# Reordering the opening of a two-block transformer kernel: x chunks between weight units, two row tiles per unit, products on zeros ahead

### Which function is being tuned?

```python
def rmsnorm(x, g):
    xf = x.astype(jnp.float32)
    y = xf * lax.rsqrt(jnp.mean(xf * xf, axis=-1, keepdims=True) + RMS_EPS)
    return (y * g.astype(jnp.float32)).astype(x.dtype)

def swiglu(h, w_gate, w_up, w_down):
    return (jax.nn.silu(h @ w_gate) * (h @ w_up)) @ w_down

# first_block begins with
x = x + 0.5 * swiglu(rmsnorm(x, norm_ffn1[l]), w_ffn1_gate[l], w_ffn1_up[l], w_ffn1_down[l])
```

### What does the change do?

The x chunks are taken in the order 0, 2, 1, 3 (both row tiles' first half, then both second halves). Chunk 0 is loaded ahead of the weights, chunk 2 from the other issuing engine, and chunks 1 and 3 between unit 1 and unit 2. TensorE uses units 0 and 1 for both row tiles as soon as they are there, transposes the last two chunks in between, and then takes units 2 and 3 for tile 0 and for tile 1. ScalarE squares x between the split of unit 1 and the third chunk, and unit 5 is split only after the first silu. Sixteen matmuls on zeros stand ahead: nine before the first transpose, seven before the first real product. Four of the small row loads are issued by ScalarE instead of GpSimd.

```diff
+            def x_load(c):
+                sp.dma_start(x_chunk(c), x_rows(c)).then_inc(sem(f"x_in{c}"), 16)
...
                     load_gu((base + j) % RING, wg, wu, j, slice(0, HID))
+                    if first and j == 1:
+                        x_load(1)
+                        x_load(3)
...
-            for c in range(2):
-                sp.dma_start(x_chunk(c), x_rows(c)).then_inc(sem(f"x_in{c}"), 16)
-
+            sp.dma_start(rows_a[0:8, :], t["norm_ffn1"].rearrange("a (k p) -> (a k) p", p=P)
+                         ).then_inc(sem("gain0_in"), 16)
+            x_load(0)
...
+            def opening():
+
+                for m, j in ((0, 0), (1, 0), (0, 1), (1, 1), (0, 2), (0, 3), (1, 2), (1, 3)):
+                    if j % 2 == 0:
+                        pe.wait_ge(sem("xlo_done"), 2 * (j // 2) + m + 1)
+                    if m == 0:
+                        pe.wait_ge(*lo_ready(j + 1))
+                    wh = whi[:, j * UNIT:(j + 1) * UNIT].rearrange("p (k n) -> p k n", k=2)
+                    wl = wlo[:, j * UNIT:(j + 1) * UNIT].rearrange("p (k n) -> p k n", k=2)
+                    for kk in range(2):
+                        k = 2 * j + kk
+                        last = three(bank[m][:, :], xT(xhi, k, m), xT(xlo, k, m), wh[:, kk, :], wl[:, kk, :],
+                                     k == 0, k == 7)
+                    if m == 1:
+                        last.then_inc(sem("w_used"), 1)
+                    elif j == 3:
+                        last.then_inc(sem("tile0_full"), 1)
+                    if (m, j) == (1, 0):
+                        norm_chunk(0, 2)
+                    if (m, j) == (1, 1):
+                        norm_chunk(0, 3)
...
-                tile_passes(base, (0, 1), ready=(0, 8)[f], nrm=(None, 2)[f])
                 if f == 0:
+                    opening()
                     columns()
+                else:
+                    tile_passes(base, (0, 1), ready=8, nrm=2)
...
+            zeros = sg[:, 0:256].bitcast(BF16)
+
+            def warm(n):
+
+                for _ in range(n):
+                    pe.matmul(bank[0][:, :], zeros[:, 0:P], zeros[:, 0:512], start=True, stop=True)
+
+            pe.wait_ge(sem("warm_in"), 1)
+            warm(9)
             pe.wait_ge(sem("con_in"), 16)
             pe.wait_ge(sem("gain0_in"), 16)
             pe.transpose(bank[4][:, 0:8], rows_a[0:8, :], ident[0:8, 0:8]).then_inc(sem("gain0_full"), 1)
-            for c in range(4):
+            for c in range(2):
                 norm_chunk(0, c)
+            warm(7)
             ffn(0, U_FFN1)
...
                 act.activation(sg[:, 0:HID], bank[0][:, 0:HID], ACT.Silu, scale=sm(RSTD)).then_inc(sem("silu_done"), 1)
+                if f == 0:
+                    split(5)
                 split(base + RING)
...
-            act.dma_start(rows_a[0:8, :], t["norm_ffn1"].rearrange("a (k p) -> (a k) p", p=P)
-                          ).then_inc(sem("gain0_in"), 16)
-            for c in (2, 3):
-                act.dma_start(x_chunk(c), x_rows(c)).then_inc(sem(f"x_in{c}"), 16)
-            norm_hi(0, (0, 1))
+            act.dma_start(x_chunk(2), x_rows(2)).then_inc(sem("x_in2"), 16)
+            for to, r0, nr, src in row_loads[:4]:
+                act.dma_start(to[r0:r0 + nr, :], src).then_inc(sem("rows_act"), 16)
+            norm_hi(0, (0,))
             split(0)
+            norm_hi(0, (1,))
+            split(1)
+            for m in range(M):
+                for c in (2 * m, 2 * m + 1):
+                    act.wait_ge(sem(f"x_in{c}"), 16)
+                squares(0, x, (m,))
             norm_hi(0, (2,))
-            split(1)
+            split(2)
             norm_hi(0, (3,))
-            for v in range(2, RING):
-                split(v)
-            stats(0, x)
+            split(3)
+            roots(0)
+            split(4)
...
-            for c in range(3):
+            for c in range(2):
                 scaled(0, R_GAIN, c)
             split(0)
+            split(1)
+            scaled(0, R_GAIN, 2)
+            means(0)
+            split(2)
             scaled(0, R_GAIN, 3)
-            for v in range(1, RING):
-                split(v)
+            split(3)
+            split(4)
```

More of the change, by code:

```diff
@@ L387, in program @@
         NX_BASE = {1: 0, 2: 4, 3: 8, 4: 16, 5: 20}
+        X_ORDER = (0, 2, 1, 3)
         block = ctx.enter_context(nc.Block())
@@ L762, in norm_chunk @@
             def norm_chunk(n, c):
-                m, h = divmod(c, 2)
+                m, h = divmod(X_ORDER[c] if n == 0 else c, 2)
                 if n == 0:
-                    pe.wait_ge(sem(f"x_in{c}"), 16)
+                    pe.wait_ge(sem(f"x_in{X_ORDER[c]}"), 16)
                 else:
@@ L801, in columns @@
             def columns():
-                pe.wait_ge(sem("rows_in"), 16 * ROW_LOADS)
+                pe.wait_ge(sem("rows_in"), 16 * (ROW_LOADS - 4))
+                pe.wait_ge(sem("rows_act"), 16 * 4)
                 pe.wait_ge(sem("gain0_done"), 1)
@@ L1331, in norm_hi @@
                     act.wait_ge(sem("xg_done"), 4 * n + c + 1)
-                    act.activation(chunk_T(xhi, c), chunk_T(xg, c), ACT.Copy).then_inc(sem("xhi_done"), 1)
+                    at = X_ORDER[c] if n == 0 else c
+                    act.activation(chunk_T(xhi, at), chunk_T(xg, at), ACT.Copy).then_inc(sem("xhi_done"), 1)
             def squares(n, src, tiles=range(M)):
@@ L1878, in scaled @@
                 dve.wait_ge(sem("nt_full"), 4 * n + c + 1)
-                g = cols_a[:, gain + 4 * (c % 2):gain + 4 * (c % 2) + 4].unsqueeze(2).to_broadcast([P, 4, P])
-                dve.tensor_tensor(chunk_T(xg, c), bank4(norm_bank(n, c)), g, ALU.mult).then_inc(sem("xg_done"), 1)
+                at = X_ORDER[c] if n == 0 else c
+                g = cols_a[:, gain + 4 * (at % 2):gain + 4 * (at % 2) + 4].unsqueeze(2).to_broadcast([P, 4, P])
+                dve.tensor_tensor(chunk_T(xg, at), bank4(norm_bank(n, c)), g, ALU.mult).then_inc(sem("xg_done"), 1)
             def norm_x(n, gain, update):
@@ L1888, in norm_x, with means @@
                 scaled(n, gain, 3)
-            def rstd(n):
+            def means(n):
                 dve.wait_ge(sem("ss_done"), 2 * n + 2)
@@ L1895, in rstd @@
                 dve.reciprocal(sm(MS, 2), sm(MS, 2)).then_inc(sem("ms_done"), 1)
+            def rstd(n):
+                means(n)
                 dve.wait_ge(sem("rstd_done"), n + 1)
@@ L2044, in add_proj @@
                 return update
+            dve.memset(sg[:, 0:256], 0.0).then_inc(sem("warm_in"), 1)
             dve.memset(av(TABX, [16], 32, 1), MASKED).then_inc(sem("tabx"), 1)
@@ L2074, in chain @@
                 dve.wait_ge(sem(name), n)
-            rstd(0)
+            dve.wait_ge(sem("rstd_done"), 1)
             g0 = cols_a[:, R_GAMMA:R_GAMMA + 16].rearrange("p (z l h) -> p z l h", z=2, l=2)
@@ L2755, in lo @@
                     pool.wait_ge(sem("xhi_done"), 4 * n + c + 1)
-                    pool.tensor_tensor(chunk_T(xlo, c), chunk_T(xg, c), chunk_T(xhi, c).bitcast(F32), ALU.subtract
+                    at = X_ORDER[c] if n == 0 else c
+                    pool.tensor_tensor(chunk_T(xlo, at), chunk_T(xg, at), chunk_T(xhi, at).bitcast(F32), ALU.subtract
                                        ).then_inc(sem("xlo_done"), 1)
-            for to, r0, nr, src in row_loads:
+            for to, r0, nr, src in row_loads[4:]:
                 pool.dma_start(to[r0:r0 + nr, :], src).then_inc(sem("rows_in"), 16)
```

### Where does the old version spend its time?

The page is one execution under the profiler, slowest core; times in us unless marked ns, Lnnn a source line. Parts: engine busy times, 40 slices in busy tenths (PEclk is TensorE's granted clock), DMA queues, the critical chain, the costliest instruction groups (busy, mean ns, idle before and its releaser), DMA issues.

```text
span 909.1 us, 14851 instructions
## 1 busy us (share of the span) xinstructions
PE 885.2 (97%) x5193; PEld 744.1 (82%) x5193; DVE 573.6 (63%) x874; ACT 479.8 (53%) x723; POOL 129.5 (14%) x111
## 2 busy tenths in 40 slices
PE   6999999999999999999999999999999999999996
PEld 5788888888677888888888878778889899999975
DVE  5655555566666556655555567889676767667665
ACT  6544444446365556544444466666646454454464
POOL 6120000010154302000000022572011000000020
PEclk9999999999999999999999999999999999999998
DMA  9796666544663325756565537452256655655511
GB/s 315 225 266 201 204 200 196 175 143 162 208 203 122 94 83 154 226 185 187 184 194 195 185 107 240 142 161 95 80 176 197 198 194 164 202 190 168 195 55 46
DMA packets 122026, 157.23 MB, mean 173 GB/s; under 512 B 10047, under 2 KB 83011, under 8 KB 121984
## 3 DMA queue, kind: packets, MB, share of 16 engines
q1 hardware_dynamic: 119648, 151.65, 52.7%
q0 software_dynamic: 1888, 4.42, 2.0%
q10 hardware_dynamic: 448, 0.59, 0.2%
HBM read 155.56 MB, written 1.07 MB: 172 GB/s over the span
## 4 chain that ended last, share of the span: by engine, by line
PE 90%; DVE 4%; ACT 3%; DMA 2%; issue 1%; SPq 0%; DVEq 0%; ACTq 0%
PE bank L504 23%; PE bank L506 23%; PE bank L505 22%; PE bank L537 4%; PE bank L536 4%; PE bank L535 4%; PE bank L618 1%; PE bank L773 1%; PE bank L959 1%; DMA w_raw<-in_w_in 1%; DMA w_raw<-in_w_ffn_up 1%; PE bank L969 1%; DVE w_lo L1866 1%; DVE w_lo L1873 1%; ACT w_hi L1317 0%
## 5 line engine op out<-in xcount | busy, mean ns | idle before, releaser
L1873 DVE TENSOR_TENSOR w_lo<-w_raw,w_hi 128x1024 fp32r<-128x1024 f32 x180 | 220.2, 1224 | 175.9 <-ACT w_hi L1326 175.9
L1326 ACT ACTIVATE w_hi<-w_raw 128x1024 fp32r<-128x1024 f32 x180 | 190.2, 1058 | 207.3 <-PE bank L506 172.4
L504 PE MATMUL bank<-w_hi,x_hi 128*128 128x512 f32 (+1 forms) x688 | 276.5, 402 | 4.6 <-DVE w_lo L1866 1.9
L506 PE MATMUL bank<-w_hi,x_lo 128*128 128x512 f32 (+1 forms) x688 | 268.1, 390 | 0.0
L505 PE MATMUL bank<-w_lo,x_hi 128*128 128x512 f32 (+1 forms) x688 | 267.6, 389 | 0.0
L504 PEld LDWEIGHTS bank<-w_hi,x_hi 128*128 128x128 f32 x688 | 129.9, 189 | 35.0 <-issue 8.6
L506 PEld LDWEIGHTS bank<-w_hi,x_lo 128*128 128x128 f32 x688 | 129.7, 189 | 27.7
L505 PEld LDWEIGHTS bank<-w_lo,x_hi 128*128 128x128 f32 x688 | 130.1, 189 | 23.8
L1866 DVE TENSOR_TENSOR w_lo<-w_raw,w_hi 128x1024 fp32r<-128x1024 f32 x84 | 105.2, 1272 | 45.0 <-ACT w_hi L1317 44.8
L1317 ACT ACTIVATE w_hi<-w_raw 128x1024 fp32r<-128x1024 f32 x100 | 103.6, 1055 | 49.9 <-PE bank L506 37.2
L504 PE MATMUL bank<-w_hi,h_hi 128*128 128x512 f32 x272 | 107.6, 396 | 1.0 <-DVE h_lo L1983 0.5
(11 more groups left out here) (310 smaller groups left out, 884.0 us busy)
## 6 DMA issues: line engine op xcount, KB each, us to landing
w_raw<-in_w_ffn_gate SPq DMA_DIRECT2D x132, 256.0 KB, 2.9
w_raw<-in_w_ffn_up SPq DMA_DIRECT2D x132, 256.0 KB, 3.1
w_raw<-in_w_ffn_down SPq DMA_DIRECT2D x132, 256.0 KB, 3.0
w_raw<-in_w_in SPq DMA_DIRECT2D x104, 256.0 KB, 3.1
w_raw<-in_w_out SPq DMA_DIRECT2D x32, 256.0 KB, 3.4
w_raw<-in_w_ple_gate SPq DMA_DIRECT2D x16, 256.0 KB, 3.4
arena<-bias_rows POOLq DMA_DIRECT2D x8, 256.0 KB, 4.6
w_raw<-in_cmp_w_k SPq DMA_DIRECT2D x8, 256.0 KB, 3.6
```

The source lines that it names most:

```text
L504: pe.matmul(out_, hi, wh, start=start, stop=False)
L506: return pe.matmul(out_, lo, wh, start=False, stop=stop)
L1326: act.activation(whi[:, slot * UNIT:(slot + 1) * UNIT], raw[:, slot * UNIT:(slot + 1) * UNIT], ACT.Copy).then_inc(sem("hi_done"), 1)
L1873: dve.tensor_tensor(wlo[:, s_], raw[:, s_], whi[:, s_].bitcast(F32), ALU.subtract).then_inc(sem("lo_done"), 1)
```

### How long did it take before?

| what | value |
|---|---|
| time, median of 3 | 910.19 us |
| profiled execution, its own time | 910.88 us |
| its span in the trace | 909.1 us |
| TensorE busy (PE) | 885.2 us, 97% |
| VectorE busy (DVE) | 573.6 us, 63% |
| ScalarE busy (ACT) | 479.8 us, 53% |
| low part of one weight unit (L1866), mean | 1272 ns |
| first 40th of the span (22.7 us), PE busy | 6 tenths |

### What did the forecast say?

TensorE, 97% busy, was taken as the bound. A 3 us gain, eaten by some 3.3 us of waits, left the opening about 0.6 us later, plus up to 1 us before the bias product: 911.0 us, range 908.4 to 912.9.

### What happened to the run time?

About level: a run takes 0.23% more time than it did.

The changed kernel takes 911.98 us, median of 20 executions (911.09 to 915.68), against 910.34 us for the kernel before (20 executions, 909.51 to 911.74). The ratio is 1.0023, 95% interval 1.0015 to 1.0031: a little slower. The opening is here the 48 gate and up products on units 0 to 3; in the timeline it ends where the first matmul on `con,arena` starts.

The account below looks back on a forecast made before the run.

Parts of the forecast that it names:

- The serial chain: Opening, behind the fourth group: late x chunks delay the splits; unit 2 near 17.7, unit 3 near 21.4, waits some 3.3 us.
- the strongest rival: Opening: both waits shorter than summed, 1.5 us of the 3 remain, 908 us; faster by over 0.2% had chance 0.2.
- The first product: Start of the opening: unit 0 split one 0.63 us activation earlier, first product near 10.6 instead of 11.44.
- that saves twelve times 0.2, 2.4 us. Alone this would be 3 us.: First twelve products: zeros bring 0.23 us instead of 0.43, saving 2.4 us; 3 us with the earlier start.
- the forecast end of 25.5: End of the opening: three groups of six, 4.1 us, after unit 3 is ready near 21.4.
- the forecast of 0.6: End of the opening: about 0.6 us later than the 24.94 of the kernel before.
- The extra microsecond before the bias product: After the opening: units 4 to 9 and column copies come later on ScalarE and VectorE, adding up to 1 us.

### Why was the prediction right in its outline and missed two terms?

The main cause: in the new order the splits of weight units 2 and 3 stand behind the last two x chunks in the in-order queues of ScalarE and VectorE, and TensorE runs dry twice, 0.80 and 1.99 us. With only those splits moved ahead of the x chunks the kernel took 911.13 us against 910.85 (ratio 1.0003, 0.9993 to 1.0013), where the change itself has 1.0023 (1.0015 to 1.0031); both waits for weight units were gone and the opening, the 48 gate and up products on units 0 to 3, ended at 23.92 instead of 27.74 us.

- **The time.** Forecast was 911.0 us, most likely within 0.2% of before, in a range of 908.4 to 912.9, with a chance of 0.27 for slower by more than 0.2%; measured 911.98 us against 910.34, 0.23% slower. The forecast lay on the right side and about 1 us low.
- **The serial chain was right.** The prediction followed the third x chunk through transpose, gain product and high part to the split of unit 2, and the fourth chunk in the same way to the split of unit 3. Its sum gave unit 2 ready near 17.7, unit 3 near 21.4, and waits of some 3.3 us; the trace has 18.15, 21.85 and 2.79 us of waits. So the strongest rival, waits much shorter than summed and a time of 908 us, did not come. The chain could be read before the change from the durations of four short operations (0.69, 0.63, 1.06 and 1.3 to 1.7 us) and from their order in the queues. With the order alone, without products on zeros (the added matmuls that only keep TensorE busy), the kernel took 914.61 us against 910.85: the order costs 4.2 us at the end of the opening.
- **The first product came near its forecast partly by luck.** Forecast was 10.6, one activation of 0.63 us earlier, since ScalarE splits unit 0 after one x chunk rather than two; the trace has 10.90. But the first chunk's high part began at 7.69 instead of 7.00 us, so the split of unit 0 began only 0.26 earlier (8.23 against 8.49); the other 0.25 came from its low part, which took 1.46 us instead of 1.71. With the order alone the first product started at 11.34, 0.10 us earlier than before.
- **A step that failed: "that saves twelve times 0.2, 2.4 us. Alone this would be 3 us."** It took the faster pace as gained in full whatever the order. In the old order the products on zeros alone ended the opening 0.58 us earlier and the kernel took 910.23 us against 910.85 (ratio 0.9996, 0.9987 to 1.0005): at 0.23 us a product TensorE overtakes the splits of units 1 and 2 and waits. The old opening was limited almost as much by VectorE and ScalarE as by the slow products. In the new order, for which the sum was made, the saving does come: the opening ends at 29.14 without the zeros and near 26.2 with them where the clock stays up (27.74 less the 1.6 of the fall), so the forecast end of 25.5 does not suffer from this step.
- **The term that was missing: the clock falls again.** In the first trace of the change some eight products ran at 0.43 us from 23 to 26 us, with a granted clock of 0.72 and 0.50 in those stages, after TensorE had been idle for 1.99 us; a second trace shows 16 slow products, eight of them soon after an idle 2.10 us ahead of unit 0. Each such fall costs about 1.6 us. The 1.2 us that remain without it are twice the forecast of 0.6. A kernel with zeros in every gap of the opening kept the clock at 1.00 there in its trace and still ended the opening 0.9 us later than before, so the fall comes on top of the waits and is not the cause.
- **The extra microsecond before the bias product**, forecast for column copies and units that come later, did not show in the change: the bias product came 2.85 us later, the opening 2.80. It showed when the waits were taken away: the opening ended 1.02 us earlier than before and the bias product started 0.52 us later, after waits of 0.43 us for gate values and 0.36 us for column copies. The last x chunk reached ScalarE so late that its first silu started 1.16 us later than before. By this trace that limit on ScalarE and VectorE takes back what the mended order gains.
- **Only estimated:** the share of the falls. Sorted by their granted clock, eleven of twenty executions of the change have the 0.997 of traces without a fall and a median of 911.54 us, so some 1.2 of the 1.6 us are there without one. Even the fastest of the twenty (911.09) is slower than the fastest of the kernel before (909.51). Executions of the change spread over 4.6 us, of the kernel before over 2.2, and products on zeros in the gaps did not narrow that; where the falls come in executions without a trace stays open.

### What carries over to other kernels?

When transfers and TensorE work are interleaved more finely, write down for every engine the order of its queue and follow one late item through all of them: an operation whose inputs are long there must not stand behind one that waits for a late input. A faster TensorE pace is worth only what the engines that feed it can follow, so price it by the next wait that it uncovers. Gaps in TensorE's work can cost twice, once as the wait and once as slow products behind it.

### What was not expected of the hardware?

In the kernel before, the products from 11.44 to 16.7 us ran at 0.43 us while the granted clock of that stretch reads 1.00; stages with later falls, with the same 0.43 us, read 0.50 to 0.93. The slow start of this kernel has to be read from the durations of its matmuls.

After gaps of 2.0 to 2.1 us the pace fell in both traces of the change, some 0.6 to 1.5 us after TensorE had begun again, for some eight products. Not every such gap did it: the first trace of the change has 2.10 us idle ahead of unit 0 too, and no fall after it, and with the order alone gaps of 0.82 and 1.98 us were followed by none. The Trainium skill, page "TensorE: Matmul & The Clock Gate", Part 1, says that the slow state is the default and activity releases it, and that the number of slow matmuls at the start varies between runs of one kernel. The traces agree: the nine products on zeros that stand first took 4.02 us in one trace of the change and 3.53 in the other.

In the kernel with the splits moved ahead, the low part of a weight unit took 1.97 us on VectorE while GpSimd made the low part of an x chunk (1.79 us); with the other engine idle the two took 1.22 and 1.27 us. The Trainium skill, page "SBUF — State Buffer", section "SBUF: two separate sides", says that the two engines share a port pair that one operation holds as a whole; the numbers fit that, though no run here tried it by itself.
